# The first two slots of the state stage: who subtracts block 1's high half, where its squares stand, and how many taps lie between

## The diff under test

In slot -2 VectorE subtracts the high half of block 1 in one instruction, behind the sixth hook, where GpSimd had done it in eight. ScalarE squares block 1 in slot -1, behind the operations of the first tile's decay, where it had done so at the end of slot -2. In slots below 0 the first tick of the scales is left out. Slot -1 takes 1 tap behind each of its 4 units in place of 3, and every slot from 0 on takes 4 taps in place of 3, until all are done.

```diff
@@ scalar: slot(s) @@
                     last = act.activation(km[:, p], tha[:, p], ACT.Identity, scale=vec[:, 3, p:p + 1], bias=omk[:, p:p + 1])
                 last.then_inc(t1_ready, 1)
+            if s == -1:
+                squares(1)
             if has_i:
...
-            if s % 2 == 0 and s > first_slot and 0 <= m < blocks:
+            if s % 2 == 0 and 2 <= m < blocks:
                 squares(m)
@@ gpsimd: slot(s) @@
             m = (s + 4) // 2
-            if s % 2 == 0 and 1 <= m < blocks:
+            if s % 2 == 0 and 2 <= m < blocks:
                 low(m)
@@ vector: slot(s) @@
                 for m, unit in units_due(s, point):
                     raw_unit(m, unit)
                     if s < 0:
-                        conv_taps(TAPS_EARLY)
+                        conv_taps(TAPS_EARLY if s < -1 else 1)
...
             for p in range(1, NP):
                 scan(p)
-            tick()
+            if s >= 0:
+                tick()
...
             hook(5)
+            if s == -2:
+                v.wait_ge(hi_ready, 2)
+                v.tensor_tensor(xlo[:, 1], xt[:], xhi[:, 1].bitcast(F32), SUB).then_inc(lo_ready, 1)
             tick()
...
             level_d()
             if s >= 0:
-                conv_taps(1)
+                conv_taps(2)
```

## What the kernel has to compute

```python
def reference(x, ...):                      # x: (1, 4096, 1024) f32
    h = rmsnorm(x, pre_g[l])
    p = h @ w_in[l]
    ps = token_shift(p[..., :N_SHIFT], mu_shift[l])
    r, k, v, z_r = (ps[..., i * D_RWKV:(i + 1) * D_RWKV] for i in range(4))
    wd, ad = ps[..., 4 * D_RWKV:4 * D_RWKV + DECAY_LORA], ps[..., 4 * D_RWKV + DECAY_LORA:]
    w_log = -jax.nn.softplus(-(w0[l] + jnp.tanh(wd) @ w_up[l])) - 0.5
    decay = jnp.exp(-jnp.exp(w_log))
    a = jax.nn.sigmoid(a0[l] + ad @ a_up[l])
    kk = k * k_k[l]                         # then normalised per head
    k = k * (1.0 + (a - 1.0) * k_a[l])
    o = wkv7_scan(rh, decay, kh, vh, kk, a) # the state, one token after another
    o = group_norm_heads(o, gn_g[l], gn_b[l])
    o = o + jnp.sum(rh * kh * r_k[l], axis=-1, keepdims=True) * vh
    y_rwkv = o * jax.nn.silu(z_r)
    u, gt, z_c = (pc[..., i * D_CONV:(i + 1) * D_CONV] for i in range(3))
    c = causal_depthwise_conv(u * jax.nn.sigmoid(gt), dw_w[l], dw_b[l])   # 31 taps
    y_conv = jax.nn.silu(layer_norm(c, ln_g[l], ln_b[l])) * jax.nn.silu(z_c)
    out = jnp.concatenate([y_rwkv, y_conv], axis=-1) @ w_out[l]
    return x + rmsnorm(out, post_g[l])
```

## The kernel as it stood

| | |
|---|---|
| median of 3 runs | 1328.55 us |
| profiled execution, its own time | 1324.3 us |
| its span (slowest core, core 1) | 1322.5 us |
| TensorE busy | 1210.3 us (92%) |
| VectorE busy | 881.8 us (67%) |
| ScalarE busy | 719.2 us (54%) |
| GpSimd busy | 601.3 us (45%) |
| chain that ended last, by engine | PE 65%, DVE 16%, ACT 8%, issue 6%, POOL 2%, DMA 1% |

### Its profile

How to read it: one execution, slowest core, us unless ns; L and a number is a source line. 1 busy time by engine, 2 the same in 40 slices (tenths; PEclk the granted TensorE clock), 3 DMA queues, 4 the chain that set the end, 5 groups by cost and what they waited for, 6 DMA issues and landing times.

```text
span 1322.5 us, 68619 instructions; the slowest of 8 cores (1305.4 to 1322.5 us)
## 1 busy us (share of the span) xinstructions
PE 1210.3 (92%) x30884; PEld 1072.1 (81%) x30884; DVE 881.8 (67%) x1982; ACT 719.2 (54%) x1685; POOL 601.3 (45%) x880
## 2 busy tenths in 40 slices
PE   4999959999999999999999998989999998987897
PEld 3988958898888888888888888888888888986563
DVE  4899766777676767676667665676766666654552
ACT  4334246666656666656566655667656564543431
POOL 2444276364536463636354645454545353442121
PEclk9999979999999999999999999999999998998899
DMA  6424310111111110101010101010102021015000
GB/s 190 164 102 139 119 64 13 58 36 36 36 36 36 36 41 31 68 4 68 4 68 4 68 4 67 4 67 4 67 4 99 4 67 35 4 41 203 3 33 33
DMA packets 18611, 71.36 MB, mean 54 GB/s; under 512 B 1936, under 2 KB 2064, under 8 KB 16272
## 3 DMA queue, kind: packets, MB, share of 16 engines
q1 hardware_dynamic: 18320, 66.97, 14.8%
HBM read 61.72 MB, written 5.24 MB: 51 GB/s over the span
## 4 chain that ended last, share of the span: by engine, by line
PE 65%; DVE 16%; ACT 8%; issue 6%; POOL 2%; DMA 1%; DVEq 0%; SPq 0%; ACTq 0%; POOLq 0%
PE b_acc L1682 25%; PE b_banks L1805 6%; PE b_banks L1789 5%; PE b_banks L1820 5%; PE b_banks L545 4%; DVE b_X_V L1546 4%; PE b_banks L1867 2%; DVE b_conv L486 2%; PE b_acc L1732 2%; PE b_banks L1891 2%; PE b_acc L1720 2%; ACT b_xT L865 2%; PE b_banks L1905 2%; PE b_banks L1833 1%; PE b_banks L2007 1%
## 5 line engine op out<-in xcount | busy, mean ns | idle before, releaser
L1682 PE MATMUL b_acc<-b_x_hi,b_w_hi 128*128 128x256 f32 x1152 | 338.1, 294 | 0.7 <-issue 0.7
L1682 PE MATMUL b_acc<-b_x_hi,b_w_lo 128*128 128x256 f32 x1152 | 337.6, 294 | 0.0
L1682 PE MATMUL b_acc<-b_x_lo,b_w_hi 128*128 128x256 f32 x1152 | 336.1, 294 | 0.0
L900 ACT ACTIVATE b_keep<-b_raw,b_mu 128x256 f32<-128x256 f32 x144 | 73.2, 508 | 290.7 <-DVE b_raw L1356 289.5
L1682 PEld LDWEIGHTS b_acc<-b_x_hi,b_w_hi 128*128 128x128 f32 x1152 | 221.0, 192 | 6.4 <-issue 1.0
L1682 PEld LDWEIGHTS b_acc<-b_x_hi,b_w_lo 128*128 128x128 f32 x1152 | 220.5, 191 | 4.9 <-issue 0.5
L1682 PEld LDWEIGHTS b_acc<-b_x_lo,b_w_hi 128*128 128x128 f32 x1152 | 219.9, 192 | 4.9 <-issue 0.3
L1131 POOL COPY b_carry<-b_raw 128x1 f32<-128x1 f32 x144 | 37.1, 257 | 283.9 <-ACT b_raw L901 283.4
L1202 POOL TENSOR_TENSOR b_k_mod<-b_k_mod,b_mix 128x512 f32<-128x512 f32 x32 | 40.8, 1276 | 181.5 <-DVE b_log_W L1523 178.0
L1356 DVE TENSOR_TENSOR b_raw<-b_acc,b_rs 128x256 f32<-128x256 f32 x144 | 60.2, 418 | 84.5 <-PE b_acc L1682 80.1
L1805 PEld LDWEIGHTS b_banks<-b_U,b_L_T 32*32 32x32 f32 x8192 | 82.1, 106 | 33.1 <-issue 10.0
(11 more groups left out here) (223 smaller groups left out, 2908.5 us busy)
## 6 DMA issues: line engine op xcount, KB each, us to landing
b_xT<-in_xT_seen SPq DMA_DIRECT2D x16, 1024.0 KB, 4.9
b_xT<-in_x_seen SPq DMA_DIRECT2D x15, 1024.0 KB, 5.3
a_w<-in_w_units SPq DMA_DIRECT2D x20, 512.0 KB, 4.9
b_mix<-in_w_prefix SPq DMA_DIRECT2D x8, 576.0 KB, 5.3
b_ow<-in_w_out SPq DMA_DIRECT2D x4, 1024.0 KB, 12.4
a_xT<-in_xT_own SPq DMA_DIRECT2D x4, 544.0 KB, 8.3
own_mix<-a_mix SPq DMA_DIRECT2D x8, 256.0 KB, 2.2
b_x_own<-in_x_own SPq DMA_DIRECT2D x1, 2048.0 KB, 19.4
```

The costliest lines, as they stand in the source:

```text
L900: act.activation(keep[:, g % 2], raw[:, g % 2], ACT.Copy, scale=mq[:, o:o + 1])
L1682: last = pe.matmul(pj[g % 2], w[:, kb, cs], x[:, m % 2, kb], start=kb == 0 and n == first_term, stop=kb == KB - 1 and n == last_term)
```

## Forecast, written ahead of the run

The prediction took TensorE to bound almost the whole kernel, except the 35 us where the change acts, in which it waits for a serial chain. Gains of 6 + 4 less 1.5 made 8.5 us, so 1320 us, range 1311 to 1328 us.

## Timing with the edit

Run time went down by 0.64%.

| | before | changed |
|---|---|---|
| median of 20 runs | 1327.03 us | 1317.91 us |
| ratio to before, 95% interval | | 0.9936 [0.9913, 0.9958] |
| span of the profiled execution, slowest core | 1322.5 us | 1316.6 us |
| spans of the eight cores, lowest to highest | 1305.4 to 1322.5 us | 1294.1 to 1316.6 us |

The kernel became 0.64% faster, 8.5 us by the ratio. Some executions pass in a slower state of the chip: the medians count them, the ratios leave them out. The spans of the cores lie 17 to 22 us apart in one execution, more than the effect, so for all that follows I count from a common zero on each core: the start of block 0's subtraction (`b_x_lo<-b_xT,b_x_hi` on VectorE), and take the median of the eight cores. A slot is the kernel's work on one tile of 128 tokens; in slots -2 and -1 only the pipeline fills.

The account below looks back on a forecast made before the run.

Parts of the forecast that it names:

- TensorE as the one that waits, in idle time that can be won: From 165 to 200 us TensorE is busy 18.5 us and idle 16.5 us, waiting for a serial chain; the gain should stay.
- the prediction's 6 + 4: Before slot 0: 6 us from the decay starting sooner plus 4 us from slot -1, both idle time of TensorE.
- The decay starts about 6 us sooner: First tile's decay: three pieces of 14.0 us leave its path, the units' own way takes back about 8.
- The next scaled unit was to be delayed by some 3 us: On VectorE: the subtraction takes 2.28 us, starts at about 167 us and delays the next scaled unit some 3 us.
- Slot -1 saves 4 us: Slot -1: eight fewer taps of 0.7 to 1.7 us shorten VectorE's work; with the squares there, about 4 us count.
- The later taps lose 1.5 us, mostly in idle time: Slots 0 to 11: one more tap each, 0.7 us, mostly in VectorE's idle time; 1.5 us lost.
- The way to the other side: Later taps and subtraction delay VectorE work TensorE needs, squares delay slot -1's exponentials: about 1331 us; no separate chance given.

## Afterwards

### Why the prediction was right, and where two of its sizes were wrong

The prediction was 1320 us, a gain of 8.5 us; measured were 1317.9 us, and 8.5 us by the ratio. The direction, the sum and the main cause were right; two terms behind the sum, one gain and one loss, were too small by 3.1 and 3.2 us and cancelled each other. That the sum came out within 0.1 us is luck. Times below that are counted from block 0's subtraction are read from the traces on each core, and the median of the eight cores is given. The start of a slot is that of VectorE's first operation in it, `b_L_T`; in slots -2 and -1 the pipeline fills, and from slot 0 on every slot does a tile.

**The main cause.** The subtraction of block 1 on VectorE in place of GpSimd. On GpSimd the eight pieces had taken 7.9 us from first to last; on VectorE the one instruction takes 2.29 us, and the second load of x, the squares, the mixing of the key units and the decay all stood behind it. Done alone in the kernel before, the move brought the start of slot 12 forward by 5.4 of the 8.4 us; undone alone in the changed kernel, it put that start back by 5.1 us. The times agree in direction, with a ratio of 0.9942 [0.9898, 0.9986] when it is done alone and of 0.9991 [0.9952, 1.0031] when it alone is undone, but their intervals overlap, so the share rests on the starts of the slots.

**TensorE as the one that waits, in idle time that can be won (right).** The prediction said that TensorE, full elsewhere, idles 16.5 of 35 us there. Between block 0's subtraction and slot 0 it idled 16.4 us before and 6.4 us after: 10.0 us won, the prediction's 6 + 4. The start of slot 0 came forward by 13.1 us, and the 3.1 us beyond are in TensorE's busy time, 35.0 us before and 31.9 us after, with the same 206 products of the units in it.

**The decay starts about 6 us sooner (right).** Its square started 27.5 us behind block 0's subtraction before and 21.5 us after: 6.0 us. The mechanism held too. The key units now end last; their product ends at 21.5 us, only 2.3 us sooner than before, and the decay no longer waits on ScalarE for the squares. The next scaled unit was to be delayed by some 3 us; it was, from 9.8 to 12.8 us.

**Slot -1 saves 4 us (the term was too small: 7.1 us).** From the decay's start to slot 0 it took 23.9 us before and 16.8 us after. The prediction counted only VectorE's taps, eight fewer, and let 4 us of their length count. With the taps put back alone slot 0 started 6.6 us later. What was left out is TensorE's clock. In the kernel before TensorE paused 11 us in one stretch and about 5 us in another (core 1), and 20.5 us of the 51.4 us to slot 0 passed at a granted clock of 0.50, that is 1.2 GHz; about 11 us of them TensorE was busy. In the changed kernel no pause is over about 2.5 us, and 3.4 us (6.8 us in its second profile) passed at 1.2 GHz. So a delay can cost by itself and by slower products behind it: with only the subtraction put back the key product ended 2.3 us later, the next unit was scaled 3.5 us later, and slot 0 started 6.1 us later, of which 4.0 us are idle time of TensorE and 2.1 us longer busy time. That activity opens this gate, and that it has these two levels, is also what the Trainium skill says (TensorE: Matmul & The Clock Gate, Part 1); the granted clocks of this trace, 0.50 behind the long pause and 1.00 where TensorE is full, agree.

**The later taps lose 1.5 us, mostly in idle time (the step that failed).** They lose about 3.5 us. The prediction put the extra tap mostly into VectorE's idle time, without asking where in the slot it stands. It stands at the slot's end, between the last copy of one tile and `b_L_T` of the next, for which TensorE waits. From that copy to `b_L_T` it is 1.39 us in most slots with three taps and 1.97 us with four. In eight profiles slots 0 to 11 took 378.9 to 380.2 us with three taps and 382.5 to 384.0 us with four (medians of the cores). With the early edits kept and only the fourth tap taken out they took 380.2 us against 383.6 us. Nor was it one more tap in each of the twelve slots: the traces show eight more in slots 0 to 11 together, since the taps run out in slot 10. Another 1.1 us or so was lost in slot 0, with a pause of TensorE that the profile puts down to nothing; it stayed when the tap was taken out, and its cause is open.

**The sum.** 6.0 + 7.1 us gained before slot 0, 4.7 us lost from slot 0 to slot 11: 8.4 us, against a predicted 6 + 4 - 1.5 = 8.5 us.

**The edits don't add up one by one.** Undone singly, the three parts moved the start of slot 0 by 6.1 us (subtraction), 4.3 us (squares) and 6.6 us (taps), 17.0 us together where the change brought 13.1 us. At slot 12 they were worth 5.1, 3.4 and 1.5 us. Two profiles of the changed kernel differ by 0.8 us there, so the 1.5 us of the taps are barely clear of that. In the time neither move can be seen: with the taps put back the ratio to the kernel before was 0.9948 [0.9920, 0.9977], with the squares put back 0.9952 [0.9910, 0.9994], and for the whole change 0.9936 [0.9913, 0.9958].

**The way to the other side.** The prediction's rival was that the later taps, the subtraction's new place and the squares' new place eat the gain, for a time of about 1331 us. The taps' move did give back most of its own gain, 5.1 of 6.6 us from slot 0 to slot 12. The subtraction's new place brought the main gain. The squares' new place did no harm, since the decay's exponentials behind them still came 4.0 us sooner (at 26.4 us in place of 30.3 us). With the squares put back at the end of slot -2 the start of slot 12 was 3.4 us later.

### What to carry to other kernels

Work that is moved out of a stall has to be put down somewhere: look at what it stands in front of there, not at the engine's average share of idle time. A tap of 0.7 us between the last instruction of one iteration and the first of the next can cost most of its length although that engine is idle for a third of the whole kernel: eight taps of 0.66 us, 5.3 us in all, cost about 3.5 us here. When several edits act on one chain, do one alone and undo one alone; if both numbers agree, as 5.4 and 5.1 us here, that edit's share is known. When the effect is under 1% and the intervals of the times overlap, count from a common instruction in the traces.

### What the runs showed of the hardware

- Small operations of VectorE stretch beside GpSimd's products. The two instructions of the scales' diagonal took 0.48 us together with no GpSimd instruction beside them (kernel before, all cores), 0.86 us in the changed kernel and 2.62 us with the squares put back; an operation on two numbers a partition went from 0.17 to 1.25 us. The Trainium skill (SBUF — State Buffer, Who interferes with whom) states that the two engines share a pair of ports, and that a `tensor_scalar` of VectorE can take it, so that one waits until the other's whole instruction is done. The trace with the squares put back agrees: the two instructions of the diagonal took 1.40 and 1.30 us (core 1), and each ended 0.08 us after one of GpSimd's two products of 1.26 us.
- TensorE's clock made a pause dear: in its pauses of 7 to 11 us the granted clock fell to 0.50 and stayed there for 7 to 14 us, of which 4 to 7 us lay behind the pause. After pauses of 2.0 to 2.5 us some cores stayed at 1.00 and others fell to 0.50, for 3.4 us and now and then for 6.8 us.
- TensorE paused, up to 2.39 us from one product to the next, among 16 like products of slot 0, with nothing in the profile that it waited for: in at most 2 of 8 cores of the kernels with three taps in slot -1, in 5 to 8 of the others.
